# Convolution stores by ScalarE, its copy of the next tile ahead of Silu, two buffers for the recurrence's values, attention's first pairs one product earlier

**Profiler page.** The page is one execution under the profiler, slowest core; times in us unless marked ns, Lnnn a source line. Parts: engine busy times, 40 slices in busy tenths (PEclk is TensorE's granted clock), DMA queues, the critical chain, the costliest instruction groups (busy, mean ns, idle before and its releaser), DMA issues.

```text
span 1884.3 us, 26814 instructions
## 1 busy us (share of the span) xinstructions
PE 1843.5 (98%) x9891; PEld 1517.9 (81%) x9891; DVE 1086.0 (58%) x2229; ACT 692.7 (37%) x1392; POOL 595.1 (32%) x959
## 2 busy tenths in 40 slices
PE   8999999999999999979989999999998999999998
PEld 8888878888888887868878887888886777788887
DVE  6556465775667535563142233566864777776665
ACT  7321111233444432221020111435636667555552
POOL 2112222223642124211211122021214777544442
PEclk9999999999999999989999999999998999999999
DMA  6223142356897667757566668687767776867663
GB/s 195 96 79 118 61 130 82 103 180 232 310 270 250 197 166 164 176 121 195 141 170 201 206 208 271 191 245 232 225 208 237 228 229 228 272 219 240 230 229 112
DMA packets 292302, 360.18 MB, mean 191 GB/s; under 512 B 42950, under 2 KB 202598, under 8 KB 292140
## 3 DMA queue, kind: packets, MB, share of 16 engines
q1 hardware_dynamic: 227180, 231.57, 40.2%
q0 software_dynamic: 40656, 103.83, 18.6%
q10 hardware_dynamic: 24336, 23.08, 3.9%
HBM read 251.34 MB, written 133.75 MB: 204 GB/s over the span
## 4 chain that ended last, share of the span: by engine, by line
PE 47%; DMA 3%; DVE 2%; issue 1%; ACT 1%; POOL 1%; SPq 0%; POOLq 0%; DVEq 0%; ACTq 0%
PE banks L145 8%; PE banks L147 8%; PE banks L146 8%; PE banks L2597 3%; PE banks L2236 3%; PE banks L2237 3%; PE banks L2238 3%; PE banks L2559 3%; PE banks L2579 2%; PE banks L3191 1%; PE banks L2884 1%; PE banks L3193 1%; DMA mzc<-fso 1%; PE banks L3161 1%; PE banks L2580 1%
## 5 line engine op out<-in xcount | busy, mean ns | idle before, releaser
L145 PE MATMUL banks<-hT,wu 128*128 128x512 f32 (+1 forms) x528 | 204.8, 388 | 0.9 <-DVE wu L512 0.6
L147 PE MATMUL banks<-hT,wu 128*128 128x512 f32 (+1 forms) x528 | 202.4, 383 | 0.0
L146 PE MATMUL banks<-hT,wu 128*128 128x512 f32 (+1 forms) x528 | 202.1, 383 | 0.0
L145 PE MATMUL banks<-wub,iT 128*128 128x512 f32 x384 | 155.2, 404 | 12.0 <-ACT cu L1550 11.5
L147 PE MATMUL banks<-wub,iT 128*128 128x512 f32 x384 | 151.6, 395 | 0.0
L146 PE MATMUL banks<-wub,iT 128*128 128x512 f32 x384 | 151.5, 395 | 0.0
L2236 PE MATMUL banks<-fx,ft 128*128 128x512 f32 x336 | 131.0, 390 | 1.5 <-issue 0.8
L2238 PE MATMUL banks<-fx,ft 128*128 128x512 f32 x336 | 130.7, 389 | 0.0
L2237 PE MATMUL banks<-fx,ft 128*128 128x512 f32 x336 | 130.7, 389 | 0.0
L145 PEld LDWEIGHTS banks<-hT,wu 128*128 128x128 f32 x528 | 99.3, 188 | 25.0 <-ACT ub L470 4.3
L147 PEld LDWEIGHTS banks<-hT,wu 128*128 128x128 f32 x528 | 99.2, 188 | 19.9
(11 more groups left out here) (331 smaller groups left out, 4551.9 us busy)
## 6 DMA issues: line engine op xcount, KB each, us to landing
hsum<-hT POOLq DMA_DIRECT2D x16, 1024.0 KB, 12.2
wa<-in_w_ada SPq DMA_DIRECT2D x48, 256.0 KB
iraw<-in_w_in SPq DMA_DIRECT2D x24, 512.0 KB, 5.4
wsum<-in_w_in POOLq DMA_DIRECT2D x18, 512.0 KB, 8.5
fts<-wsum SPq DMA_DIRECT2D x36, 256.0 KB, 3.6
yT<-sg POOLq DMA_DIRECT2D x32, 256.0 KB, 3.4
oraw<-yT SPq DMA_DIRECT2D x32, 256.0 KB, 5.0
xr<-in_x SPq DMA_DIRECT2D x16, 512.0 KB, 4.6
```

The costliest lines, as they stand in the source:

```text
L145: e.matmul(ps, lh, rh, start=first, stop=False)
L146: e.matmul(ps, lh, rl, start=False, stop=False)
L147: return e.matmul(ps, ll, rh, start=False, stop=last)
```

**Starting point.**

- median of 3 runs: 1881.7 us (1881.04 to 1891.87)
- the profiled execution: 1886.09 us, its span 1884.3
- busy TensorE: 1843.5 us, 98% of the span
- busy VectorE, ScalarE, GpSimd: 1086.0, 692.7, 595.1 us
- granted TensorE clock, mean: 0.990

**Task.**

```python
def centred_short_conv(u, w, b):          # CONV_W = 5
    out = up[:, 0:T] * w[0]
    for j in range(1, CONV_W):
        out = out + up[:, j:j + T] * w[j]
    return out + b

def hybrid_mixer(h, w_in, b_in, conv_w, conv_b, rpb, ml_norm_w, w_out):
    (na_q, na_k, na_v, na_z, ml_q, ml_k, ml_v, ml_o, ml_z,
     i_f, f_f, i_b, f_b) = jnp.split(h @ w_in + b_in, split_idx, axis=-1)
    na_out = neighbourhood_attention(na_q, na_k, na_v, rpb) * jax.nn.silu(na_z)
    qk = jax.nn.silu(centred_short_conv(jnp.concatenate([ml_q, ml_k], axis=-1), conv_w, conv_b))
    mq, mk = jnp.split(qk, 2, axis=-1)
    ...                                    # mLSTM forwards and backwards, in chunks:
    #   C_new = decay * C + einsum('bhs,bhse,bhsd->bhed', w, v_c, k_c)
    ml_out = hm * jax.nn.silu(ml_z)
    return jnp.concatenate([na_out, ml_out], axis=-1) @ w_out
```

**Modification.** Seven edits. The convolution's Silu and store go into a new function `conv_end`, written by ScalarE behind the next tile's copy, and the store is issued by ScalarE. GpSimd's loop has nothing left for a convolution tile but sums. The bias rows of mv, nv and mo share one buffer, loaded four tiles ahead. SyncE writes the loads and stores of the recurrence one tile earlier (`states.sp(e, w, n + 1)`), still ahead of the tile's weight load. The values of the recurrence have two buffers. In the fast part one half of the first difference is loaded a tile after the other, the next operand a tile later, and the first four weight splits a tile earlier. Attention's first pairs are written ahead of product N - 2 (82) instead of N - 1 (83).

```diff
-        self.st_st, self.ca_st, self.v_st = k.dsems("st_st", 2, "pool"), k.dsems("ca_st", 2, "pool"), k.dsems("v_st", 2)
+        self.st_st, self.ca_st, self.v_st = k.dsems("st_st", 2, "pool"), k.dsems("ca_st", 2), k.dsems("v_st", 2)
...
-            states.sp(e, w, n)
-            if name == "nv":
-                if m == 0:
-
-                    w.wait_ge(*self.row_step.ge(NT))
-                    e.dma_start(self.br[:, 0, :], io["b_in_2"][0, 7 * W:8 * W].partition_broadcast(P)).then_inc(*self.row_in.inc())
+            for x, b in ((1, 2), (2, 7)):
+                if n + 4 == self.row0[x]:
+
+                    w.wait_ge(*self.row_step.ge(NT * x))
+                    e.dma_start(self.br[:], io["b_in_2"][0, b * W:(b + 1) * W].partition_broadcast(P)).then_inc(*self.row_in.inc())
+            states.sp(e, w, n + 1)
             for x in range(*self.after[n]):
                 self.load(e, w, x)
+
+    def conv_end(self, e, w, n):
+        name, u, tb = self.work[n]
+        i, j, ca = self.convs[n], PLAN[u][1], self.ca[self.convs[n] % 2]
+        left, right = (2 if tb == 0 else 0), (W + 2 if tb == 3 else W)
+        o0 = tb * W - 2 + left
+        w.wait_ge(*self.conv_step.ge(5 * i + 5))
+        e.activation(ca[:, left:right], ca[:, left:right], ACT.Silu).then_inc(*self.conv_out.inc())
+        w.wait_ge(*self.conv_out.last())
+        e.dma_start(self.k.s[name][j * P:(j + 1) * P, o0:o0 + right - left], ca[:, left:right]).then_inc(*self.ca_st[i % 2].inc())
...
+            if n - 1 in self.convs and n not in self.convs:
+                self.conv_end(e, w, n - 1)
...
                 e.activation(cu[:, 4:4 + W], pb, ACT.Identity, bias=bc[:, bcol:bcol + 1]).then_inc(*self.biased.inc())
-                left, right = (2 if tb == 0 else 0), (W + 2 if tb == 3 else W)
-                w.wait_ge(*self.conv_step.ge(5 * i + 5))
-                e.activation(ca[:, left:right], ca[:, left:right], ACT.Silu).then_inc(*self.conv_out.inc())
+                if n - 1 in self.convs:
+                    self.conv_end(e, w, n - 1)
...
             states.pool(e, w, n)
-            if name in ("mq", "mk"):
...
-                w.wait_ge(*self.conv_out.ge(i + 1))
-                e.dma_start(k.s[name][rows, o0:o0 + right - left], self.ca[i % 2][:, left:right]).then_inc(*self.ca_st[i % 2].inc())
-            elif name in ("nz", "gates", "mv", "mo"):
+            if name in ("nz", "gates", "mv", "mo"):
...
-        if b is not None:
+        if b is not None and half:
             self.quarter_load(e, self.xb[i], half, b, s)
...
-        if m in (3, 5, 7, 9, 11, 13):
+        if m == 8:
+            self.quarter_load(e, self.xb[1], 0, self.LEFT[1][1], self.x_in[0])
+        if m in (3, 5, 7, 10, 11, 13):
...
-        if m == 14:
+        if m == 13:
             for j in range(4):
                 self.weights_high(e, w, j)
...
-            if j == self.N - 1:
+            if j == self.N - 2:
                 att.first_act(e, w)
...
-        self.v, self.wv = k.at("sv", 172, [P, 4, P + 1]), k.at("swv", 174.03125, [P, 4, P + 1])
+        self.v, self.wv = [k.at(f"sv{i}", (172, 180.125)[i], [P, 4, P + 1]) for i in range(2)], k.at("swv", 174.03125, [P, 4, P + 1])
...
-                if i >= 1:
-                    w.wait_ge(*self.weighed.ge(i))
-                e.dma_start(self.v[:, :, 0:P], k.s["mv"][cs, :].rearrange("t (h e) -> t h e", h=4)).then_inc(*self.v_in.inc())
+                if i >= 2:
+                    w.wait_ge(*self.weighed.ge(i - 1))
+                e.dma_start(self.v[i % 2][:, :, 0:P], k.s["mv"][cs, :].rearrange("t (h e) -> t h e", h=4)).then_inc(*self.v_in[i % 2].inc())
```

More of the change, by code:

```diff
@@ L1307, in __init__ @@
         self.mo0 = next(n for n, x in enumerate(work) if x[0] == "mo")
+        self.row0 = [next(n for n, y in enumerate(work) if y[0] == x) for x in ROW_BLOCKS]
         self.mv0 = next(n for n, x in enumerate(work) if x[0] == "mv")
@@ L1474, in sp @@
                     w.wait_ge(*out.t_st[i].ge(8))
-                for x, b in enumerate((6, 2)):
-                    e.dma_start(self.br[:, x, :], io["b_in_2"][0, b * W:(b + 1) * W].partition_broadcast(P)).then_inc(*self.row_in.inc())
+                e.dma_start(self.br[:], io["b_in_2"][0, 6 * W:7 * W].partition_broadcast(P)).then_inc(*self.row_in.inc())
                 e.dma_start(self.wgr[:], self.win[:, :, 36 * P:36 * P + 16]).then_inc(*self.wg_in.inc())
-            states.sp(e, w, n)
-            if name == "nv":
-                if m == 0:
-                    w.wait_ge(*self.row_step.ge(NT))
-                    e.dma_start(self.br[:, 0, :], io["b_in_2"][0, 7 * W:8 * W].partition_broadcast(P)).then_inc(*self.row_in.inc())
+            for x, b in ((1, 2), (2, 7)):
[3 more added lines that the diff above has]
+            states.sp(e, w, n + 1)
             for x in range(*self.after[n]):
                 self.load(e, w, x)
+    def conv_end(self, e, w, n):
[7 more added lines that the diff above has]
+        e.dma_start(self.k.s[name][j * P:(j + 1) * P, o0:o0 + right - left], ca[:, left:right]).then_inc(*self.ca_st[i % 2].inc())
     def values_store(self, e, w, n):
@@ L1537, in act @@
                 bcol = (4 if name == "mq" else 5) * 4 + j
-                cu, ca = self.row(i), self.ca[i % 2]
+                cu = self.row(i)
                 w.wait_ge(*self.full.ge(n + 1))
@@ L1623, in dve @@
                 x = ROW_BLOCKS.index(name)
-                w.wait_ge(*self.row_in.ge((2, 2, 3)[x]))
+                w.wait_ge(*self.row_in.ge(x + 1))
                 self.buffer_free(w, i)
-                e.tensor_tensor(self.st[i % 2][:], pb, self.br[:, x % 2, :], ALU.add).then_inc(*self.row_step.inc())
+                e.tensor_tensor(self.st[i % 2][:], pb, self.br[:], ALU.add).then_inc(*self.row_step.inc())
             out.tail_dve(e, w, n)
@@ L2856, in pool @@
             self.done(w)
-            e.memset(self.v[:, :, P:P + 1], 1.0).then_inc(*self.g.const.inc())
+            for x in range(2):
+                e.memset(self.v[x][:, :, P:P + 1], 1.0).then_inc(*self.g.const.inc())
             w.wait_ge(*self.g.const.last())
@@ L2860, in pool @@
             c, d, i = self.at(s)
-            w.wait_ge(*self.v_in.ge(i + 1))
+            w.wait_ge(*self.v_in[i % 2].ge(i // 2 + 1))
             if i >= 1:
```

11 lines of the change are left out of this document (4 added, 7 removed).

**Forecast.** TensorE is nearly always busy, so only its stops can be won: 13.8 + 7.4 + 4.5 + 0.8 + 2.5 - 5.1 - 14.3 = 9.6 us off the profiled 1886.1; adjusted towards the runs' median, 1874 us, range 1859 to 1886.

**Outcome.** The edit saved 0.53% of the run time.

The changed kernel takes 1872.55 us (median of 10 runs, 1869.12 to 1875.61) against 1882.11 us for the kernel before (10 runs, 1880.61 to 1891.87): ratio 0.9947, 95% interval 0.9935 to 0.9958. Forecast was 1874, range 1859 to 1886, "within 1%" at 0.78. The profiled execution took 1874.66 us with a span of 1872.8, 11.5 less than before.

A forecast was written before the change was run, and what follows sets the result against it.

The forecast's parts named there:

- the circle: Tiles 79 to 82: weight load waits for a state store, that for the previous weights' split; 8.8 us a turn.
- D: TensorE's 0.8 us wait between the tiles and the fast part's products; earlier splits win 0.8 us.
- E: Start of attention, two TensorE stops of some 2.3 us; starting pairs 0 and 1 earlier wins 2.5 us.
- F: Tiles 79 to 82: weight loads for mo come late behind state stores, 14.3 us lost, mostly TensorE idle.
- A: Tile 43: TensorE's 11.5 us stop for ScalarE's convolution copy goes whole, 13.8 us won with slow clock and refilling.
- B: TensorE's 5.2 us stop for the keys' transfer goes by loading them a tile earlier, 7.4 us won.
- G: Tile 63: unit 19's weight load now waits for TensorE's first transposes, a new stop costing 5.1 us.
- C: TensorE's 2.6 us stop for a state update, store beside 1 MB loads; spreading the loads wins 4.5 us.
- The first (the circle does not bind): Rival: overlooked slack, or loads landing before needed, spares the loss at tiles 79 to 82; 1860 us, chance 0.16.
- The second: Rival: convolution stores stay slow on the new queue because DMA engines are full; stop at tile 43 stays; 1888, chance 0.06.
- The third: Rival: weight loads at tiles 79 to 82 land as slowly as in the crowded stretch (8 to 13 us); 1887, chance 0.07.
- The fourth: Rival: A and F as computed, but C and E give nothing because other transfers collide; 1881 us, chance 0.13.

The follow-up runs named there:

- The order alone: Kernel before with Silu behind the next tile's copy, the convolution store still issued by GpSimd: 1868.38 us, 0.9938.
- the queue alone: Kernel before with ScalarE issuing the convolution stores, Silu still ahead of the next tile's copy: 1883.69 us, 1.0002.
- The convolution part by itself: Kernel before with only Silu and store behind the next tile's copy and the store issued by ScalarE: 1862.66 us, 0.9900.
- the shift undone: Changed kernel with SyncE's recurrence loads and stores back at their old tile, all other edits kept: 1859.85 us, 0.9893.
- mo's loads first: Changed kernel with the weight loads for mo (tiles 79 to 82) written ahead of the recurrence's loads and stores: 1859.85 us, 0.9877.

**Why the prediction was right, and where it was not.**

The time was right within 1.5 us, the sum of terms within 2. That close a hit is partly luck: in the ledger the circle is 3.0 us off and the keys 1.9 on one side, D and E 3.0 on the other. F came by the mechanism given, with its start mis-sized, and D's wait is gone as said. A and B had nearly the right size for another cause, G was less than half of what I charged, C's cause is open, and E was worth nothing that I can show.

*A, the stop at tile 43: -13.8 predicted, -14.3 measured, wrong cause.* The step that failed is "tile n+2 finds its buffer free, and the debt is paid at every tile". I had named both sources of the debt and then put the weight on the stores. The order alone wins 8.0, the queue alone 0.8, and in the changed kernel VectorE waits as long for stores as before. What I overlooked is that the two delays are not added but hidden in each other: in a row of copy, passes and Silu, VectorE's wait for a store falls partly into time that it would have waited for the copy. Its waits for the copy bear this out: 13.7 us before, 19.2 with the queue alone, 6.3 with the order alone, 4.3 in the changed kernel (730 to 860).

*The cost of the crowded first half, put at 0:* the mk stores land in 7.4 us instead of 4.0, against the 3 to 5 that I named as a sign, but no stop of TensorE comes of it, and tiles 42 and 43 are at its pace.

*B and G, the keys: -2.3 predicted, -4.2 measured, wrong cause.* The sentence "it now goes out before the third weight load of this stretch" took the date for the cure, and the 7.4 us left only 0.3 for the weights split that is late next. That was the step that failed: with the keys freed alone, by the queue or by the shift, 6.4 or 5.2 us of stop for those weights take their place and nothing is won (139.2 and 138.7 against 138.0). The 0.47 us for `wub` right behind the keys' stop in the earlier trace rows is its trace. The convolution part by itself wins 7.1 us: its queue takes the 1 MB sum from ahead of the key load, its order brings the weight splits earlier, and the order alone gives 4.0. The changed kernel keeps 4.2 of the 7.1. Two things take back the rest: unit 19's load behind the transposes (G, 1.3 to 2.1 by the runs, 5.1 predicted) and the bias row, now ahead of the weights, for which I had counted nothing (3.3 with the shift undone); they overlap, so they do not add up. Beside that bias row the shift is worth 1.1 to 1.9 us, little more than profiles of one program differ there; on the kernel before, without it, nothing. No run has the shift with the convolution part and without that row.

*F, the circle: +14.3 predicted, +11.3 against before, right mechanism.* The turns took 8.9, 8.9 and 8.7 us (8.8 predicted), the last landing 4.6 (4.6 predicted). Too large was the start. I let unit 20's load go out at 1080.0, 3.0 us behind tile 79's sum; it went 0.9 behind (1059.48 and 1058.62), and landed in 5.1 instead of 6.1 us. Together 3.1, which is the difference. Against the kernels without the circle it costs some 9 to 13 us.

*C: -4.5 predicted, -4.1 measured;* the cause is open, as above. *D and E: -3.3 predicted, -0.3 measured.* D's 0.8 us is gone from the list of waits. E's gain at the transposes came (they start 239.1 us behind tile 98's sum instead of 241.4), and seems given back in the next stop, 3.0 us for VectorE's copy of the first pair. What failed is the condition that the clock stays up: it is 0.50 from 1430 to 1435, as it was before from 1445 to 1450.

*The rivals.* The first (the circle does not bind) is refuted by the turns in the trace and by the runs without the circle, which give just the 1860 us that it named. The second has half a truth: the Trainium skill's section Issuing engines are not separate DMA queues (DMA: Bandwidth & Descriptors) says that a queue of one's own brings no DMA engines of one's own. By that rule the stores should have stayed slow, and beside seven sums they did (7.4 us), and the queue alone won nothing. But the mq stores got faster by the queue (8.5 to 3.9 us with it alone), and 1888 us did not come, because the time of a store was not what set the stop. The third fails by its condition: landings of 4.6 to 5.1 us, under 7.2. The fourth holds for E only.

*A version that beats both.* Convolution part, spread transfers and early pairs, without shift, value buffer and bias row: 0.9875 of the kernel before. With mo's loads first the changed kernel gives 0.9877, no difference that can be told.

**What to carry to other kernels.**

When two delays stand in one ring (a copy behind Silu, a buffer behind its store), take each away alone before giving either the credit: their sum of waits in the list says nothing of it. The same holds for two things that are late for one engine, as keys and weights here: look at what would hold it right behind the stop that you count as won. An in-order queue that loads weights must not be made to wait for the output of an engine that splits those weights; look at every instruction that is moved ahead of a load, and ask what it waits for. And a slow transfer is first a question of what large one was issued just ahead of it, not of its own date.

**What was not expected of the hardware.**

Moving 256 KB stores to an idle queue did not by itself make them fast: 7.4 us on ScalarE's queue beside back-to-back sums of 1 MB (4.0 before, on GpSimd's), 2.9 us without them. A 256 KB key load issued 2.0 us behind such a sum took 13.6 us; with the sum 10 and 12 us ahead it took 4.7 and 4.2. And the granted clock did not fall for the 2.2 us stop in nv (1.00 there), but did for the 2.1 and 6.7 us stops that follow each other at tiles 83 and 84 (0.50 from 1090 to 1095).
